# Latent attention: when GpSimd's window sums start, and which engines finish the pooling

**Trace summary.** The page is one execution under the profiler, slowest core; times in us unless marked ns, Lnnn a source line. Parts: engine busy times, 40 slices in busy tenths (PEclk is TensorE's granted clock), DMA queues, the critical chain, the costliest instruction groups (busy, mean ns, idle before and its releaser), DMA issues.

```text
span 2802.9 us, 33660 instructions
## 1 busy us (share of the span) xinstructions
PE 2769.1 (99%) x12834; PEld 2292.8 (82%) x12834; DVE 1431.4 (51%) x1390; ACT 1000.2 (36%) x1088; POOL 508.1 (18%) x364
## 2 busy tenths in 40 slices
PE   8999999999999999999989999999999999999999
PEld 6978789878888888888768888888888888888887
DVE  5778666556664354443576443434443455643422
ACT  3433534444442243432253443324433222243421
POOL 1124104040011220052112110121000221500100
PEclk9999999999999999999999999999999999999999
DMA  4222123322223322233202222222222323222232
GB/s 164 76 76 70 40 106 121 106 75 92 103 90 105 105 92 103 91 104 105 98 31 73 93 90 105 98 102 101 97 97 91 116 93 105 90 93 102 90 105 90
DMA packets 38812, 265.03 MB, mean 95 GB/s; under 512 B 4432, under 2 KB 4816, under 8 KB 7376
## 3 DMA queue, kind: packets, MB, share of 16 engines
q1 hardware_dynamic: 37152, 259.01, 26.8%
q10 hardware_dynamic: 1584, 4.93, 0.5%
HBM read 261.84 MB, written 2.10 MB: 94 GB/s over the span
## 4 chain that ended last, share of the span: by engine, by line
PE 96%; DVE 2%; ACT 1%; issue 0%; DMA 0%; POOL 0%; DVEq 0%; SPq 0%; POOLq 0%; ACTq 0%
PE ps L1747 30%; PE ps L1749 30%; PE ps L1748 30%; PE ps L1903 1%; PE ps L1985 1%; PE ps L2308 1%; PE ps L2016 1%; PE ps L2280 1%; PE ps L1925 1%; DVE w_lo L884 1%; PE ps L2292 0%; DVE lat_lo L1400 0%; ACT w_hi L445 0%; DMA stage<-in_stream 0%; PE ps L1787 0%
## 5 line engine op out<-in xcount | busy, mean ns | idle before, releaser
L1747 PE MATMUL ps<-x_hi,w_hi 128*128 128x512 f32 x2400 | 944.5, 394 | 12.6 <-DVE w_lo L959 12.6
L445 ACT ACTIVATE w_hi<-stage 128x2048 fp32r<-128x2048 f32 x241 | 462.2, 1918 | 1357.2 <-PE ps L1749 1355.8
L1749 PE MATMUL ps<-x_hi,w_lo 128*128 128x512 f32 x2400 | 934.4, 389 | 0.0
L1748 PE MATMUL ps<-x_lo,w_hi 128*128 128x512 f32 x2400 | 934.3, 389 | 0.0
L884 DVE TENSOR_TENSOR w_lo<-stage,w_hi 128x2048 fp32r<-128x2048 f32 x241 | 601.8, 2497 | 400.7 <-ACT w_hi L445 400.7
L1747 PEld LDWEIGHTS ps<-x_hi,w_hi 128*128 128x128 f32 x2400 | 451.0, 188 | 108.6 <-DVE x_lo L966 12.6
L1748 PEld LDWEIGHTS ps<-x_lo,w_hi 128*128 128x128 f32 x2400 | 451.1, 188 | 95.3 <-issue 3.8
L1749 PEld LDWEIGHTS ps<-x_hi,w_lo 128*128 128x128 f32 x2400 | 450.7, 188 | 94.8
L1747 PE MATMUL ps<-f_hi,w_hi 128*128 128x512 f32 x880 | 342.7, 389 | 0.0
L1748 PE MATMUL ps<-f_lo,w_hi 128*128 128x512 f32 x880 | 342.3, 389 | 0.0
L1749 PE MATMUL ps<-f_hi,w_lo 128*128 128x512 f32 x880 | 342.3, 389 | 0.0
(11 more groups left out here) (396 smaller groups left out, 2614.4 us busy)
## 6 DMA issues: line engine op xcount, KB each, us to landing
stage<-in_stream SPq DMA_DIRECT2D x242, 1024.0 KB, 4.9
h<-in_x SPq DMA_DIRECT2D x4, 512.0 KB, 7.3
h<-in_x ACTq DMA_DIRECT2D x2, 1024.0 KB, 5.3
out_x<-h SPq DMA_DIRECT2D x8, 256.0 KB, 5.8
stage<-in_stream SPq DMA_DIRECT2D x4, 256.0 KB, 8.3
mem_raw<-in_mem ACTq DMA_DIRECT2D x1, 1024.0 KB, 5.1
mask_f<-in_constants ACTq DMA_DIRECT2D x1, 448.0 KB, 3.5
pos_i<-in_positions ACTq DMA_DIRECT2D x1, 256.0 KB, 2.6
```

The lines of the kernel that those rows point to most:

```text
L445: act.activation(w_hi[slot][:, :], stage[slot][:, :], ACT.Copy).then_inc(hi_ready, 1)
L1747: pe.matmul(out_ap, wh, xh, start=first, stop=False)
L1748: pe.matmul(out_ap, wh, xl, start=False, stop=False)
L1749: return pe.matmul(out_ap, wl, xh, start=False, stop=last)
```

**Starting point.**

| what | value |
| --- | --- |
| time, median of 3 | 2806.04 us |
| profiled execution: its time / its span | 2804.71 us / 2802.9 us |
| busy PE / DVE / ACT / POOL over the span | 99% / 51% / 36% / 18% |
| chain that ended last: PE / DVE / ACT | 96% / 2% / 1% |
| 1410 to 1420 us: PE / DVE / POOL busy | 5.22 / 8.97 / 8.50 us of 10 |
| two `lat_lo` of DVE at 1399.65 us | 1.23 us |
| `hd_rlo` of DVE, start | 1424.82 us |
| `lat_r` and `hd_r` reciprocals of DVE, each | 3.35 us |
| one 128x512 multiplication of POOL (`up_b`), mean | 1.096 us |

**Reference program.**

```python
z = hn @ w_in
u, q_lat, kv_lat, k_rope = split(z, [512, 896, 1152])
# pooling: u as 4 groups of 128, windows of 2, 4, 8, 16 tokens back
mean_g[t] = sum(u_g[t-w+1 : t+1]) / min(t + 1, w)
pooled = mean - u
pool_out = (pooled @ w_pool) * pool_scale           # group by group
# latent attention: 8 heads
q = rms_norm(q_lat) @ w_q_up ; kv = rms_norm(kv_lat) @ w_kv_up
q, k = rotary(rms_norm(q)), rotary(rms_norm(k))
attn = causal_attention(q, k, v)
return concat([pool_out, attn]) @ w_out
```

**Patch.** POOL's additions wait for the fifth `lat_lo` of DVE instead of a weight chunk's remainder (`lo_ready`). DVE forms the three query-side `lat_lo` together after the second key tile instead of two there and one a tile later. The multiplication by 1/w goes to ACT, in place in `win`, between its third and fourth head squares; the subtraction of `u` goes to POOL behind its corrections; DVE's fused multiply-and-subtract is dropped. DVE's remainders `pl_lo` come after query tile 13 and its key instead of after tile 12.

```diff
--- before.py
+++ after.py
@@ -313,6 +313,7 @@
 
         rope2_landed, lat_sq, lat_stat, lat_std, lat_recip, lat_n, lat_hi_ready, lat_ready = (
             sem("rope2_landed"), sem("lat_sq"), sem("lat_stat"), sem("lat_std"), sem("lat_recip"), sem("lat_n"), sem("lat_hi_ready"), sem("lat_ready"))
+        pool_scaled = sem("pool_scaled")
         u_pad, pool_step, pl_hi_ready, pl_ready, mla_tile, cat0_hi, cat0_ready = (
             sem("u_pad"), sem("pool_step"), sem("pl_hi_ready"), sem("pl_ready"), sem("mla_tile"), sem("cat0_hi"), sem("cat0_ready"))
         mla_const, t5_ready, kr_sum, kr_copied = sem("mla_const"), sem("t5_ready"), sem("kr_sum"), sem("kr_copied")
@@ -796,6 +797,11 @@
             act.activation(hd_rhi[:, :], hd_r[:, :], ACT.Copy).then_inc(hd_rhi_ready, 1)
             for i in range(1, 8):
                 head_square(i)
+                if i == 2:
+                    for g in range(4):
+                        act.wait_ge(pool_step, 4 + g + 1)
+                        b = win[:, g if g % 2 == 0 else g + 3, PAD:PAD + S]
+                        act.activation(b, b, ACT.Copy, scale=0.5 ** (g + 1)).then_inc(pool_scaled, 1)
                 if i == 3:
                     for g in range(4):
                         act.wait_ge(pool_step, 8 + g + 1)
@@ -1442,8 +1448,8 @@
 
             for i in range(7):
                 mla_evac(i)
-                if i in (1, 2):
-                    for n in range(2 * i - 2, min(2 * i, 3)):
+                if i == 1:
+                    for n in range(3):
                         lat_rest(2 + n, n)
             dve.wait_ge(hd_std, 1)
             dve.reciprocal(hd_r[:, :], hd_r[:, :]).then_inc(hd_rstd, 1)
@@ -1458,12 +1464,7 @@
                 mla_evac(8 + i)
                 for v in SPREAD_AT[i]:
                     key_normed(v)
-                if i == 2:
-                    dve.wait_ge(pool_step, 8)
-                    for g in range(4):
-                        u = u_p[:, g, PAD:PAD + S]
-                        dve.scalar_tensor_tensor(u, win[:, g if g % 2 == 0 else g + 3, PAD:PAD + S], 0.5 ** (g + 1), u, ALU.mult, ALU.subtract).then_inc(pool_step, 1)
-                if i == 4:
+                if i == 5:
                     for g in range(4):
                         dve.wait_ge(pl_hi_ready, g + 1)
                         dve.tensor_tensor(pl_lo[:, g, :], u_p[:, g, PAD:PAD + S], pl_hi[:, g, :].bitcast(F32), ALU.subtract).then_inc(pl_ready, 1)
@@ -1690,7 +1691,7 @@
             pool.memset(win[:, :, 0:PAD], 0.0).then_inc(u_pad, 1)
             pool.wait_ge(u_pad, 1)
             pool.wait_ge(acc_evac, T0["a_in"] + 10)
-            pool.wait_ge(lo_ready, C0["mla"] + 2)
+            pool.wait_ge(lat_ready, 5)
 
             def window(i, g, shift=0):
 
@@ -1710,6 +1711,11 @@
             for g in range(4):
                 b = window(g + 1, slice(g, g + 1))[:, :, 0:16]
                 pool.tensor_tensor(b, b, cnt[:, g:g + 1, :], ALU.mult).then_inc(pool_step, 1)
+            for g in range(4):
+                b = window(g + 1, slice(g, g + 1))
+                pool.wait_ge(pool_scaled, g + 1)
+                u = u_p[:, g:g + 1, PAD:PAD + S]
+                pool.tensor_tensor(u, b, u, ALU.subtract).then_inc(pool_step, 1)
 
             sums("a_out")
             up("up2")
```

**Effect.** The edit hardly moved the run time (-0.27%).

The changed kernel takes 2797.94 us (median of 9 runs, 2797.82 to 2798.59), the kernel before 2806.04 us (9 runs, 2804.63 to 2806.38): a ratio of 0.9973, 95% interval 0.9963 to 0.9983, so 8.1 us less. The profiled executions took 2804.71 and 2797.86 us, with spans of 2802.9 and 2796.1 us: the two traces differ by 6.8 us and the medians by 8.1, as the profiled execution of before was one of its quickest.

What follows compares the result with a forecast made beforehand. PE, 99% busy, was taken to bound the kernel. 4.6 + 0.9 - 1.2 - 1.0 + 1.0 gave about 4.3 us, stated as 4.6 because losses may partly hide: 2801.4 us, between 2798.8 and 2803.6.

Steps and rivals of the forecast that it cites:

- the prediction's reading that they end as the additions end: Two DVE subtractions before the key tile 2 copy: 6.65 us, not 1.23, each ending with a POOL addition; whole-instruction SBUF shut-out.
- 4.6 us from PE's wait ahead of value tile 6: Ahead of value tile 6: DVE copies key tile 2 near 1409.3, not 1413.96 us; PE resumes about 4.6 us earlier.
- 0.9 us from the granted clock: At the six matmuls after that gap: clock, 0.83 before, should stay up without the gap, worth about 0.9 us.
- 5.5: Subtotal in us at value tile 6: 4.6 from PE's earlier resumption plus 0.9 from the clock, before losses.
- 1.2 us lost where the remainder of the reciprocal roots meets POOL's last addition: Near 1419 us: DVE's remainder of the reciprocal roots meets POOL's last addition, now running to about 1421, losing about 1.2 us.
- 1.0 us lost where the weight's remainder meets POOL's subtractions: DVE's weight remainder (2.28 us) meets POOL's new subtractions, each 1.1 to 1.6 us, and loses about 1; key scaling and PE wait.
- 1.0 us won at the fifth key spread: DVE loses 2.49 us of multiply-and-subtract ahead of keys PE waited 0.96 us for; that gap closes, worth 1.0 us.
- nothing from the later place of the pooling's remainders: Moving the pooling's remainders later in DVE's stream moves work but removes none; given no gain.
- losses of 2.2 us: The two DVE clashes subtracted: 1.2 at the reciprocal roots' remainder, 1.0 at the weight remainder; may partly hide under PE's work.
- forecast of 4.6 us: Predicted total gain for the kernel: sum about 4.3 us, stated as 4.6 because the two losses may partly hide.

**Why the prediction was right in direction and too small.**

**The cause.** In the kernel before, VectorE's subtractions with both inputs in SBUF stood still while GpSimd's additions ran: two of them took 6.65 us where they take 1.23 alone, VectorE emptied a PSUM bank that much later, and TensorE waited 4.81 us. The first of the two ended 0.55 us behind the end of GpSimd's addition of 3.90 us (1410.88 against 1410.33), the second 0.55 us behind the end of the next one (1414.03 against 1413.48): each waited out one addition and then did its own work, so the prediction's reading that they end as the additions end is off by that much. Holding GpSimd back until the subtractions are done, as the only edit, took the kernel from 2805.33 to 2799.03 us. The whole change without that edit took 2806.98 us, so nothing was gained. Cutting GpSimd's additions into short instructions, at the old start, gave 2799.74 us. The whole change took 2797.94 us, against 2806.04 before. The prediction named this mechanism and the later start as the source, and the runs bear that out.

The Trainium skill, "SBUF — State Buffer", section "SBUF: two separate sides", describes the port pair that VectorE and GpSimd share as a lock held for a whole instruction and not as a split of bandwidth. By that rule short instructions shorten the wait while the amount of data stays; the trace agrees, with 2.39 us instead of 6.65 for the two subtractions. Its section "Who interferes with whom" says that a VectorE instruction with at most one SBUF input, outside the two-port modes, stays free of this; the trace agrees for the reciprocal, which took 3.35 us both beside GpSimd's additions and without them.

**The time.** 2801.4 us was forecast, with a range of 2798.8 to 2803.6; the kernel took 2797.94 us. Going through the sum, on the time from the first key copy to the first product of the scores (42.50 us before, 35.34 after):

- *4.6 us from PE's wait ahead of value tile 6, whose bank VectorE had still to empty of the third key tile:* it was 4.81 us, and no wait is left at that place. Right. The third key copy started at 1409.43 us, where 1409.3 was worked out.
- *0.9 us from the granted clock:* too small. The granted clock between 1410 and 1420 us did rise from 0.83 to 1.00, and the six products of value tile 6 came back as said (0.94 us), but the eight small products that sum the keys' squares right behind them also ran slowly: they took 1.71 us before and 1.06 after, 0.65 more. The 0.83 held both: if those 10 us held nothing but the two levels of 2.4 and 1.2 GHz, 3.4 us were at the lower, which costs up to 1.7 us (an estimate from the 0.83); 0.94 and 0.65 make 1.59. By the end of these, 6.36 us were won (1418.96 - 1406.18 = 12.78 us before, 1412.85 - 1406.43 = 6.42 after), not 5.5.
- *1.2 us lost where the remainder of the reciprocal roots meets POOL's last addition:* half of it. The remainder took 1.29 us instead of 0.69, 0.6 us more. It was ready at 1420.00 us, ahead of the first product that needs it (1420.40), so nothing was lost there; but VectorE's stream behind it came that much later, and PE's wait for the first scaled key, ahead of the third key spread (spreads are the products that bring the reciprocal roots to a key's partitions, where VectorE scales the key), grew from 0.71 to 1.34 us. Three other kernels show the same relation, a remainder of 0.71, 0.81 and 1.27 us with a wait of 0.75, 0.86 and 1.31: GpSimd's additions in pieces, GpSimd's later start alone, and the whole change with the pooling's two operations on VectorE. In the kernel without the later start PE came later itself, and there was no such wait.
- *1.0 us lost where the weight's remainder meets POOL's subtractions:* this is the step that failed most plainly. It took its undisturbed 2.28 us. VectorE had begun it at 1421.24 us and GpSimd's first subtraction came at 1421.80, so it was GpSimd that stood still: that subtraction took 2.85 us, the median of the four was 1.30. The prediction charged the clash to the wrong engine. With GpSimd's later start as the only change, GpSimd's four corrections began 0.04 us behind the weight's remainder and took 2.86 us instead of 0.93, and the remainder again kept its 2.28 us. The Trainium skill, "SBUF — State Buffer", section "Who interferes with whom", says that issue order decides which of the two blocks; the traces agree in both places.
- *1.0 us won at the fifth key spread:* right, the wait of 0.96 us is gone, and with the two operations put back on VectorE it returns at 0.96 us. Counted from start to start it is worth a little more: from the last product ahead of the spread to the first projection product behind it 1.91 us passed before (1433.44 to 1435.35) and 0.70 after (1427.94 to 1428.64), 1.21 less, as TensorE's products overlap and the first two starts behind the wait lay 0.34 us apart instead of 0.23.
- *nothing from the later place of the pooling's remainders:* PE's wait of 0.69 us ahead of the last key spread is gone, because the key it needs now stands ahead of these remainders. About 0.3 us of it turned into a wait for the remainders themselves, and 0.2 us into a longer one ahead of the scores.

Rows of before and then of after that these steps rest on:

```profile
1417.25 1.71 PE L2194 MATMUL ps<-hd_q,pc 128*32 128x512 f32 x8
...
1424.82 0.69 DVE L1453 TENSOR_TENSOR hd_rlo<-sq,hd_rhi 128x512 fp32r<-128x512 f32 x1 [1.16 <-ACT hd_rhi L796]
...
1430.40 0.50 PE L2244 MATMUL ps<-hd_rhi,ident_r 128*128 128x512 f32 x1 [0.71 <-DVE k_h L1441]
...
1444.53 0.49 PE L2244 MATMUL ps<-hd_rhi,ident_r 128*128 128x512 f32 x1 [0.69 <-DVE k_h L1441]
```

```profile
1411.79 1.06 PE L2200 MATMUL ps<-hd_q,pc 128*32 128x512 f32 x8
...
1424.89 0.49 PE L2250 MATMUL ps<-hd_rhi,ident_r 128*128 128x512 f32 x1 [1.34 <-DVE k_h L1447]
...
1437.90 0.47 PE L1753 MATMUL ps<-pl_hi,w_hi 128*128 128x512 f32 x1 [0.31 <-DVE pl_lo L1470]
```

Together: 6.36 - 0.63 + 0.96 + 0.69 - 0.3 - 0.2 is 6.9, and with 1.21 in place of 0.96 it is 7.1, near the 7.16 us measured over the stage. Of the losses of 2.2 us that the sum took off, of which the prediction let 0.3 hide, only 0.6 came about, and the clock gave 0.65 us more: these two made the forecast of 4.6 us too small. The rest of the miss is not in the stage: the medians lie 8.1 us apart and the two traces 6.8. The kernel before spreads over 1.8 us in its nine runs and its traced run was near the low end; why it spreads was not examined.

**The shares.** On the same stretch, GpSimd's later start alone is worth 6.54 of the 7.16 us. The pooling's two operations moved off VectorE are worth 1.18 us when taken from the full change. The two add to more than the whole, because the rest of the change cost something: with the later start, the new order and the later place of the pooling's remainders, but the pooling's two operations on VectorE, the stretch was 36.52 us, with the later start alone 35.96. The two traces show where the 0.56 us came about. With three remainders formed in one go the third key copy starts 0.6 us later (3.00 us behind the first copy, not 2.40), and the eight small products 0.30 us later (5.38, not 5.08). The remainder of the reciprocal roots takes 1.27 us, not 0.81, and the third key spread starts 0.77 us later (18.46, not 17.69). At the first product of the pooling the lag is down to 0.29 us (32.66, not 32.37), as the wait of 0.69 us ahead of the last key spread is gone; ahead of the scores it grows again. The later place of the pooling's remainders was not run alone, so its share is read from these traces and not shown by an edit.

**What to carry to other kernels.**

Where VectorE subtracts or adds two SBUF operands and GpSimd works at the same time, look in the timeline for VectorE instructions that take several times their own median; then start GpSimd's long instructions behind VectorE's urgent ones, or cut them short, since VectorE waits out at most the one that is running. When a clash is moved, ask which of the two starts first in the new order: here a VectorE instruction that started first kept its time (2.28 us), and GpSimd, which had slack, paid for it. GpSimd's additions beside the subtractions were not quite free either: in the kernel before each of the four took 0.3 us more than after (3.90, 3.07, 2.22 and 1.60 us against 3.60, 2.75, 1.90 and 1.29). A delay that is hidden at the first product behind it can come out at a later one; and a gap in TensorE costs also the slow products that follow it.

**What the runs showed of the hardware that had not been expected.**

- Cut into four, an addition of 2048 columns on GpSimd let VectorE through so often that 4.81 us of waiting fell to 0.55 us; it cost GpSimd 1.78 us (5.68 against 3.90). The three pieces of the next addition, with none of the VectorE remainders left to run beside them, took 1.04 us each, so four such pieces would take about 4.2 us (an estimate), which leaves about 1.5 us of the 5.68 beside the three subtractions that ran among the pieces. That these turns are the cause of the 1.5 us is argued, not shown.
- VectorE's copies from PSUM and its reciprocal from SBUF to SBUF kept their times beside GpSimd's additions (0.67 and 3.35 us): of what VectorE ran beside them, only the subtractions with two SBUF inputs stood still.
- After 4.81 us without work TensorE's products of 0.39 us took 0.63 us; after 0.55 us without work, in the kernel with the additions in pieces, they did not slow and the granted clock between 1406 and 1420 us was 1.00.
